# Where the second half's input is split in a two-half hybrid encoder layer

### What is the reference?

```python
h = h + 0.5 * swiglu_ffn(rmsnorm(h), w_gate1, w_up1, w_down1)        # D_FF = 2816
n = rmsnorm(h); proj = n @ w_in                                       # q k v, gates, beta, decay
q, k, v = silu(causal_conv4(q, k, v)); q, k = l2norm(q), l2norm(k)
o = gated_delta_rule_chunked(q, k, v, beta, log_alpha)                # 8 heads of 128
y_a = (rmsnorm(o) * silu(g_out)) @ dn_w_o
y_b = spatial_gating(gelu(u), gelu(v2)) @ gm_w_o
h = h + (sigmoid(ga) * y_a + sigmoid(gb) * y_b) @ w_out
h = h + 0.5 * swiglu_ffn(rmsnorm(h), w_gate2, w_up2, w_down2)
out = rmsnorm(h)
```

### What was edited?

There are two parts. First, x of the second half gets its own place: in the second half the buffers of x and of the FFN's middle change places (`xs_hi`, `xs_lo`, `mids_hi`, `mids_lo`, indexed by the half), so the second half's x goes into `hh` and `hl`, which stand empty during the first half's projections. The conversions are spread over the projection units: high parts on ACT at k4, k5, v0 to v5 (`X_HIGH`), low parts on DVE at k5, k6, v1 to v6 (`X_LOW`), each ahead of the unit's own convolution or SiLU. The wait for v7's end becomes one for the end of the first half's last down unit. Whatever lies over these tiles later changes its address with them. Second, ACT's part of stage "G" of the chunks 0 and 4 moves from the head of the chunk loop into `kv_pieces`, ahead of the last v unit's SiLU.

```diff
+X_HIGH = [("k", 4), ("k", 5)] + [("v", j) for j in range(6)]
+X_LOW = [("k", 5), ("k", 6)] + [("v", j) for j in (1, 2, 3, 4, 5, 6)]
...
+        xs_hi, xs_lo, mids_hi, mids_lo = (xh, hh), (xl, hl), (hh, xh), (hl, xl)
+        XH_AT, XL_AT, HH_AT, HL_AT = HH_AT, HL_AT, XH_AT, XL_AT
...
# ACT, kv_pieces
-                    if p == 0 and at == ("v", HEADS - 1):
-                        act.wait_ge(acc_done, u.u + 1)
-                        for k in range(DT):
-                            act.wait_ge(x_in[1][k // (DT // 2)], 16)
-                            A(xh[:, k, :], h[:, k, :], ACT.Copy, scale=vecs[:, V_N1 + k:V_N1 + k + 1]).then_inc(nm["hi"], 1)
+                    if p == 0 and at in X_HIGH:
+                        k = X_HIGH.index(at)
+                        act.wait_ge(acc_done, ffn[0][-1].u + 1)
+                        act.wait_ge(x_in[1][k // (DT // 2)], 16)
+                        A(hh[:, k, :], h[:, k, :], ACT.Copy, scale=vecs[:, V_N1 + k:V_N1 + k + 1]).then_inc(nm["hi"], 1)
+                    if u is kv[p][-1]:
+                        stage(NCH * p, "G")
...
# ACT, both chunk loops
-                    stage(c, s)
+                    if c % NCH or s != "G":
+                        stage(c, s)
...
# DVE, low
-                STT(xl[:, k, :], h[:, k, :], vecs[:, vcol + k:vcol + k + 1], xh[:, k, :].bitcast(f32), mult, sub)\
+                STT(xs_lo[i // 2][:, k, :], h[:, k, :], vecs[:, vcol + k:vcol + k + 1],
+                    xs_hi[i // 2][:, k, :].bitcast(f32), mult, sub)\
...
# DVE, kv_pieces
-                    if at == ("v", HEADS - 1) and p == 0:
-                        for k in range(DT):
-                            low(2, k, V_N1)
+                    if p == 0 and at in X_LOW:
+                        low(2, X_LOW.index(at), V_N1)
...
# PE
-                    features(u, xh, xl, ready=(nm["ready"], DT * 2 * u.p) if u.kind == "gate" and u.i == 0 else None,
+                    features(u, xs_hi[u.p], xs_lo[u.p], ready=(nm["ready"], DT * 2 * u.p) if u.kind == "gate" and u.i == 0 else None,
...
-                    features(u, hh, hl, ready=(ff["ready"], t0) if u.i == 0 else None)
+                    features(u, mids_hi[u.p], mids_lo[u.p], ready=(ff["ready"], t0) if u.i == 0 else None)
...
-                        features(u, xh, xl, ready=(nm["ready"], DT * (2 * p + 1)) if at == ("k", 0) else None)
+                        features(u, xs_hi[p], xs_lo[p], ready=(nm["ready"], DT * (2 * p + 1)) if at == ("k", 0) else None)
...
-                    features(u, xh, xl)
+                    features(u, hh, hl)
```

More of the change, by code:

```diff
@@ L645, in ffn_piece @@
                     act.wait_ge(ff["prod"], ffi(u) + 1)
-                    A(hh[:, u.i - sum(FF_GROUPS[:u.g]), :], up_s[:, :], ACT.Copy).then_inc(ff["hi"], 1)
+                    A(mids_hi[u.p][:, u.i - sum(FF_GROUPS[:u.g]), :], up_s[:, :], ACT.Copy).then_inc(ff["hi"], 1)
                 elif u.g == len(FF_GROUPS) - 1:
@@ L649, in ffn_piece @@
                     act.wait_ge(ff["down"], dni(u) + 1)
-                    A(xh[:, u.i, :], h[:, u.i, :], ACT.Copy, scale=vecs[:, V_NM + u.i:V_NM + u.i + 1]).then_inc(nm["hi"], 1)
+                    A(xs_hi[u.p][:, u.i, :], h[:, u.i, :], ACT.Copy, scale=vecs[:, V_NM + u.i:V_NM + u.i + 1]).then_inc(nm["hi"], 1)
                     square(i, u.i)
@@ L950, in hidden_low @@
                     t = u.i - sum(FF_GROUPS[:u.g])
-                    TT(hl[:, t, :], up_s[:, :], hh[:, t, :].bitcast(f32), sub).then_inc(ff["ready"], 1)
+                    TT(mids_lo[u.p][:, t, :], up_s[:, :], mids_hi[u.p][:, t, :].bitcast(f32), sub).then_inc(ff["ready"], 1)
             def ffn_piece(u):
```

### What does the profiler show before the change?

The page is one execution under the profiler, slowest core; times in us unless marked ns, Lnnn a source line. Parts: engine busy times, 40 slices in busy tenths (PEclk is TensorE's granted clock), DMA queues, the critical chain, the costliest instruction groups (busy, mean ns, idle before and its releaser), DMA issues.

```text
span 1412.2 us, 25195 instructions; the slowest of 8 cores (1401.6 to 1412.2 us)
## 1 busy us (share of the span) xinstructions
PE 1357.5 (96%) x10746; PEld 1068.6 (76%) x10746; DVE 756.6 (54%) x1249; ACT 552.6 (39%) x823; POOL 139.6 (10%) x174
## 2 busy tenths in 40 slices
PE   6999999999999899999999999999978998999997
PEld 5788888888877688887888788787767665654786
DVE  4544344344668765354464435556775453423897
ACT  4422232223456642322342233345642351322785
POOL 1000000000275100000000000123311011010000
PEclk9999999999999999999999999999998999999999
DMA  5333333332433222222213222222216665447895
GB/s 169 112 104 90 102 93 102 92 99 73 140 101 100 63 76 88 78 71 80 89 62 90 76 75 68 69 84 75 89 61 190 188 192 180 137 150 251 262 338 191
DMA packets 47343, 167.74 MB, mean 119 GB/s; under 512 B 5280, under 2 KB 5424, under 8 KB 47232
## 3 DMA queue, kind: packets, MB, share of 16 engines
q1 hardware_dynamic: 45792, 161.31, 36.7%
q0 software_dynamic: 1296, 4.56, 1.0%
q10 hardware_dynamic: 144, 0.26, 0.0%
HBM read 165.58 MB, written 0.52 MB: 118 GB/s over the span
## 4 chain that ended last, share of the span: by engine, by line
PE 91%; DVE 5%; ACT 2%; issue 2%; DMA 1%; SPq 0%; DVEq 0%; ACTq 0%
PE acc L1353 21%; PE acc L1354 20%; PE acc L1355 20%; PE acc L1402 8%; PE acc L1373 2%; PE acc L1375 2%; PE acc L1374 2%; PE aux L1567 2%; PE aux L1557 1%; PE acc L1387 1%; PE aux L1609 1%; DVE w_lo L914 1%; PE aux L1450 1%; PE aux L1524 1%; PE aux L1537 1%
## 5 line engine op out<-in xcount | busy, mean ns | idle before, releaser
L620 ACT ACTIVATE w_hi<-w_raw 128x1024 fp32r<-128x1024 f32 (+1 forms) x236 | 245.1, 1041 | 566.4 <-PE acc L1355 550.1
L1353 PE MATMUL acc<-xh,w_hi 128*128 128x512 f32 (+1 forms) x960 | 386.9, 403 | 7.5 <-DVE xl L921 5.7
L1354 PE MATMUL acc<-xl,w_hi 128*128 128x512 f32 (+1 forms) x960 | 376.4, 392 | 0.0
L1355 PE MATMUL acc<-xh,w_lo 128*128 128x512 f32 (+1 forms) x960 | 376.2, 392 | 0.0
L914 DVE TENSOR_TENSOR w_lo<-w_raw,w_hi 128x1024 fp32r<-128x1024 f32 (+1 forms) x202 | 240.6, 1201 | 54.1 <-ACT w_hi L620 53.0
L1353 PEld LDWEIGHTS acc<-xh,w_hi 128*128 128x128 f32 (+1 forms) x960 | 180.9, 188 | 50.1 <-issue 8.8
L1354 PEld LDWEIGHTS acc<-xl,w_hi 128*128 128x128 f32 (+1 forms) x960 | 181.0, 188 | 39.6 <-issue 3.0
L1355 PEld LDWEIGHTS acc<-xh,w_lo 128*128 128x128 f32 (+1 forms) x960 | 180.8, 188 | 39.7
L1353 PE MATMUL acc<-hh,w_hi 128*128 128x512 f32 x352 | 139.6, 396 | 0.0
L1354 PE MATMUL acc<-hl,w_hi 128*128 128x512 f32 x352 | 137.1, 389 | 0.0
L1355 PE MATMUL acc<-hh,w_lo 128*128 128x512 f32 x352 | 137.1, 389 | 0.0
(11 more groups left out here) (287 smaller groups left out, 1587.4 us busy)
## 6 DMA issues: line engine op xcount, KB each, us to landing
w_raw<-in_w_gate SPq DMA_DIRECT2D x44, 512.0 KB, 3.5
w_raw<-in_w_up SPq DMA_DIRECT2D x44, 512.0 KB, 3.5
w_raw<-in_w_gu SPq DMA_DIRECT2D x44, 512.0 KB, 5.9
w_raw<-in_w_mix SPq DMA_DIRECT2D x40, 512.0 KB, 4.4
w_raw<-in_w_down SPq DMA_DIRECT2D x32, 512.0 KB, 3.6
w_raw<-in_w_dn SPq DMA_DIRECT2D x22, 512.0 KB, 10.1
w_raw<-in_w_k SPq DMA_DIRECT2D x16, 512.0 KB, 3.5
w_raw<-in_w_v SPq DMA_DIRECT2D x16, 512.0 KB, 3.4
```

The source lines that it names most:

```text
L620: A(his[b][:, 0:w], raws[r][:, 0:w], ACT.Copy).then_inc(w_hi_done, 1)
L1353: MM(o, hi[:, k, :], a[:, k, part], start=(k == 0), stop=False)
L1354: MM(o, hi[:, k, :], z_[:, k, part], start=False, stop=False)
L1355: last = MM(o, lo[:, k, :], a[:, k, part], start=False, stop=(k == kt - 1))
```

### How long did it take before?

| | us |
|---|---|
| median of 3 runs | 1438.87 |
| all runs | 1412.19, 1438.87, 1502.11 |
| the profiled execution's own time | 1414.05 |
| its span on the slowest core (core 7) | 1412.2 |
| span over the eight cores | 1401.6 to 1412.2 |

### What was expected?

PE, busy for 96% of the span, bounds the kernel; its 5.7 us wait for x counts. 8.5 - 0.2 - 0.35 - 0.3 + 0.2 = 7.85 us off 1414.05 gives 1406.2 us, range 1401 to 1432.

### Faster or slower?

Change in run time: -0.59%.

The changed kernel took 1405.13 us (median of 6 runs, 1402.29 to 1478.91); the kernel before took 1414.08 us beside it (6 runs, 1412.19 to 1502.11). The ratio is 0.9941 with a 95% interval of 0.9924 to 0.9958, which is 6 to 11 us; the forecast was 1406.2 us. Ratios here leave out executions in which one half of the chip, at a lower granted clock, ran over 1% longer than the other, and those over 1.5% above the fastest of their kernel; where too few are left, there is no ratio. The profiled execution of after took 1402.54 us; its slowest core is core 5, its cores span 1394.9 to 1400.7 us.

The account below looks back on a forecast made before the run.

Parts of the forecast that it names:

- The place and the size of the gain: Second half's first gate: PE's wait for x goes, winning 8.5 us, some 5.9 idle and 2.6 half clock.
- The collision at k5: First low part on DVE meets POOL's split, ends about 422.65, and the convolution starts 1.9 us late.
- The rival that all would: Projections: every low part collides with POOL at 2.30 us each, giving 1415 to 1417.5 us; chance 0.07.
- v1: First half's projections: PE waits 0.2 us for POOL's late weight split at unit v1.
- v2: First half's projections: PE waits 0.35 us at unit v2 for the bank that v0's convolution frees.
- none over 0.5: Sign of being right: only small PE waits at units v1 and v2, each at most 0.5 us.
- A stretch at half clock in it: Sign of being wrong: PE running at half clock somewhere in the projections, 383 to 482 us.
- Later units: v3 to v5 lag 0, no wait at v4; after v6, 0.3 us at the decay matmuls for the keys' scaling.
- the renamed wait: Decay matmuls: PE waits about 2.3 us for the keys' scaling instead of 0.3, giving 1408.2 us; chance 0.15.
- The second part: Exponentials moved up: takes away PE's 0.17 us wait in the first half, worth 0 in the second.
- ACT at nothing, the buffers at nothing: ACT's eight conversions of 0.63 us each cost nothing; exchanging the buffers moves no instruction.
- Nothing won: PE arrives early, but something with its own time, such as late loads, takes it back: 1414 us; chance 0.06.

Follow-up runs that it names:

- Experiment 9: Kernel before, plus 25 unread filler matmuls in PE's wait ahead of the second half's first gate; no ratio, gate unit 5.55 us instead of 8.04.
- experiment 5: Changed kernel with each of the eight low parts written twice; ratio to the kernel before 0.9966.
- experiment 2: Changed kernel with low parts moved into DVE's idle time at v4 and v5, high parts 6 and 7 both at v4; ratio 0.9927, median 1403.21 us.
- experiment 3: Changed kernel plus four unread filler matmuls on PE ahead of v2; first-half to second-half transposes take 557.3 to 557.6 us.
- experiment 6: Changed kernel without its second part, exponentials back at the head of the chunk loop; ratio 1.0135, median 1430.23 us.
- experiment 8: Kernel before with only the buffers exchanged, x still split at v7; first-half to second-half transposes take 565.0 to 565.3 us.
- experiment 7: Kernel before with only the exponentials moved up (the second part), x split as before; ratio 1.0029.
- experiment 1: Changed kernel run again with no edit; ratio 0.9947, median 1405.91 us.
- experiment 4: Changed kernel with both first low parts at k6, the later ones at v1 to v6; first-half to second-half transposes take 557.2 to 557.6 us.
- experiment 12: Changed kernel without its second part, plus 16 filler matmuls ahead of the first chunk's kk matmuls; median 1428.71 us, ratio 1.0076.

### Why the prediction came out as it did

- **The place and the size of the gain: right.** The wait for x was 5.9 us of idle time and 2.6 of half clock, and both are gone: the gate starts 0.23 behind the last projection matmul, its unit takes 489.06 + 0.23 - 483.85 = 5.44, the decay matmuls come 6.05 us after the last projection matmul, within the 5.7 to 6.5 named. Experiment 9 shows the half clock to belong to the idle time.
- **The collision at k5: right.** Forecast "POOL's end + 0.55"; POOL's split ended at 421.29, the low part at 421.84. The Trainium skill, "SBUF — State Buffer", section "Who interferes with whom", has the two instructions lock each other out for a whole one; the row agrees, 2.35 us against 0.75, and one of eight low parts met it fully. The rival that all would is refuted: there the decay matmuls start 0.9 later than before, here 6.5 us earlier in the span.
- **v1: forecast 0.2, there was none.** Lag 1.8 (436.83 against 435.83, and PE 0.79 earlier in this span) instead of 1.9, and a split that ends 0.12 us ahead was early enough. In experiment 5, with more lag, the wait is there, for POOL's split as named.
- **v2: right in place and cause, short in size.** Forecast 0.35, measured 0.66, over the "none over 0.5". The lag of v0's convolution was 446.25 - 445.56 with PE 0.79 earlier in this span (436.95 against 437.74): 1.48 instead of 1.3; and the 0.2 that v1's wait was to take off wasn't there. The step that failed is what stands behind it: I costed the wait as a wait. The clock fell behind it on half of the cores, 1.6 us on each. "A stretch at half clock in it" was named as a sign against the forecast, and it was there. Experiments 2 and 3 take it away in two ways.
- **Later units: right.** No wait at v4: the low part of 1.27 us starts at 463.50, behind v4's start, in what was DVE's idle time; the decay matmuls wait 0.22 for the keys' scaling, forecast 0.3, so the renamed wait (2.3) falls.
- **The second part: mis-sized.** I gave it 0.2 us, the wait that it removes in the kernel before. With PE 7.3 us earlier and the exponentials only 3.9, that wait is 3.56 (experiment 6), and the granted clock falls to 0.50 behind it on six of eight cores. On cores whose clock holds all through, the stretch is 561.3 without the second part and 557.4 with it, so the second part carries half of the 7.8 us that such a core gains. The sum came out near only because both parts were in it: it took the decay matmuls' start as the end of the path without asking when the exponentials behind them would have come.
- **ACT at nothing, the buffers at nothing: right.** No wait of PE for ACT appears in the stretch; experiment 8 shows the exchange to be worth nothing.
- **Nothing won: refuted.** The shift arrives at the second half's projections, 7.0 us less in the stretch, where the forecast has 8.05 (v1's 0.2 lies ahead of it). The difference is v2's: 0.3 of waiting beyond the forecast, and 1.6 on four of eight cores, 0.8 in the mean. The mean span gained 2.2 more than the stretch, all of it behind the stretch. That part, mean of eight cores, is 396.7 us before and 394.5 after, but also 395.0 in experiment 7, which splits x as before, and 394.0 and 396.1 in experiments 1 and 3, whose order there is that of after: it scatters by as much, and nothing shows it to be the change's. So the whole time lies within 1.1 us of the forecast (1405.13 against 1406.2) in part by luck: the stretch gained 1.0 less than forecast and the rest made up for it.

### What carries over to other kernels?

When a wait is removed, follow the path one step further, to what had been hidden behind it: here a chain of four operations on other engines (convolution, SiLU, table load, exponentials) was as late, and moving it up decided over half of the gain. Work that is moved ahead belongs where its engine is idle, not evenly one piece per unit: the same eight conversions in DVE's idle time won 2 us more. A short new wait of PE is to be costed with its clock.

### What was not expected of the hardware?

A wait of 0.66 us at v2, behind small matmuls (transposes of 64 columns, sums of one), took the granted clock to 0.50 for about 3.4 us on four of eight cores in each of two executions, on different cores; before, the same small matmuls without the wait left it at 1.00, and so did four large filler matmuls in the wait. Yet in two other kernels (experiments 4 and 12) a wait of 0.58 to 0.69 us there left all eight cores at 1.00.

A granted clock of 0.81, held for 155 us with PE busy throughout, is neither of the two levels. The Trainium skill, "TensorE: Matmul & The Clock Gate", Part 1, names a peak-current limiter that takes a whole die to 13/16 of the clock. The 0.81 agrees with 13/16; the whole die doesn't, since cores 0 and 1 stayed at 1.00 while cores 2 and 3 of their die were at 0.81, and it ended with PE still busy.
